# Prompt attention: transpositions by diagonal coefficient matrices, two steps behind the scores, and two moved transfers

### What is the reference?

```python
p_c = masked_softmax(s_c, m_c)
o_c = jnp.einsum('bghqn,bngd->bqghd', p_c.astype(vc.dtype), vc)
...
p_s = masked_softmax(s_s, m_s)
o_s = jnp.einsum('bghqk,bgqkd->bqghd', p_s.astype(vs.dtype), vs)
...
p_w = masked_softmax(s_w, m_w)
o_w = jnp.einsum('bghqk,bkgd->bqghd', p_w.astype(v_win.dtype), v_win)
g = gates.reshape(B, Tq, NSA_KV_GROUPS, NSA_HPG, 3)
o = g[..., 0:1] * o_c + g[..., 1:2] * o_s + g[..., 2:3] * o_w
...
def swiglu_ffn(x, w_in, w_out):
    g, u = jnp.split(x @ w_in, 2, axis=-1)
    return (jax.nn.silu(g) * u) @ w_out
```

### What does the change do?

A block P of probabilities is no longer scaled and then transposed. GpSimd makes a diagonal matrix D of 128x128 for each group, identity times reciprocal row sum times gate, and TensorE multiplies: the transpose of P times D. Only the compressed step is still scaled and transposed. The scaling of window blocks by ScalarE and the product of reciprocal and gate on VectorE are gone. TensorE transposes step k - 2 and multiplies step k - 3; the copies of VectorE and ScalarE move with it. The page loads for the first three samples, which GpSimd issued ahead of the steps, are issued one after each window step. In the feed-forward output stage the fetch of the parked hidden part, with its wait, moves from ahead of the first weight loads of step 1 to behind them.

```diff
-        sp.wait_ge(late_st, 16 * QUADS)
-        sp.dma_start(hid3[:, 2:KF, HT:NT], park1).then_inc(late_back_, 16)
     def late_back(sp):
         sp.dma_start(c.xTf[:, 5 * NT:], park[:, 5 * NT:]).then_inc(back[2], 16)
+        sp.wait_ge(late_st, 16 * QUADS)
+        sp.dma_start(hid3[:, 2:KF, HT:NT], park1).then_inc(late_back_, 16)
...
+    diag = [[c.xTf[:, 6144 + (2 * n + g) * P:6144 + (2 * n + g + 1) * P] for g in range(2)] for n in range(4)]
...
                     pe.wait_ge(scaled, k + 1)
-                    if kind == "w":
-                        pe.wait_ge(wscaled, scaled_by_scalar[k])
...
-                            src = pc[:, n, :] if kind == "c" else buf(k, g)[:, n * P:(n + 1) * P]
-                            mm = pe.transpose(turn_bank(k, x)[:, m * P:(m + 1) * P], src, const(c, "ident"))
+                            out = turn_bank(k, x)[:, m * P:(m + 1) * P]
+                            if kind == "c":
+                                mm = pe.transpose(out, pc[:, n, :], const(c, "ident"))
+                            else:
+                                mm = pe.matmul(out, buf(k, g)[:, n * P:(n + 1) * P], diag[slot(k)][g], start=True, stop=True, skip_group_check=True)
...
-                for k in range(NK + 4):
+                for k in range(NK + 3):
                     if k < NK:
                         scores(k)
-                    if 4 <= k:
-                        products_of(k - 4)
-                    if 3 <= k < NK + 3:
-                        turns_of(k - 3)
+                    if 3 <= k:
+                        products_of(k - 3)
+                    if 2 <= k < NK + 2:
+                        turns_of(k - 2)
...
-                        settle(dve.reciprocal(rc[slot(k)], rsum[slot(k)]))
-                        dve.tensor_tensor(coef[slot(k)], rc[slot(k)], gates_of(t, i, 1 if kind == "s" else 2), ALU.mult).then_inc(cf, 1)
+                        dve.reciprocal(rc[slot(k)], rsum[slot(k)]).then_inc(cf, 1)
...
-                def scale(k):
-                    if steps[k][1] != "w":
-                        return
-                    act.wait_ge(cf, k + 1)
-                    n = count(k) * P
-                    act.activation(buf(k, 1)[:, 0:n], buf(k, 1)[:, 0:n], ACT.Copy, scale=coef[slot(k)][:, 1:2]).then_inc(wscaled, 1)
...
-                for b in range(3):
-                    samples.pages(pool, b)
+                early_pages = [(b, n) for b in range(3) for n in range(NPG)]
...
-                        n = count(k) * P
-                        for g in range(2 if kind == "s" else 1):
-                            ins = pool.tensor_scalar(buf(k, g)[:, 0:n], buf(k, g)[:, 0:n], coef[slot(k)][:, g:g + 1], None, ALU.mult)
+                        o = t * 3 + i * 48 + (1 if kind == "s" else 2)
+                        for g in range(2):
+                            ins = pool.tensor_scalar(diag[slot(k)][g], const(c, "ident"), rc[slot(k)][:, g:g + 1], gates[:, o + 24 * g:o + 24 * g + 1],
+                                                     ALU.mult, ALU.mult)
                     ins.then_inc(scaled, 1)
+                    if kind == "w" and early_pages:
+                        samples.page(pool, *early_pages.pop(0))
```

More of the change, by code:

```diff
@@ L1299, in first_back, with late_back @@
         sp.dma_start(park1[:, 2 * last:2 * last + 2, :], X(end)).then_inc(late_st, 16)
+    def late_back(sp):
+        sp.dma_start(c.xTf[:, 5 * NT:], park[:, 5 * NT:]).then_inc(back[2], 16)
         sp.wait_ge(late_st, 16 * QUADS)
         sp.dma_start(hid3[:, 2:KF, HT:NT], park1).then_inc(late_back_, 16)
-    def late_back(sp):
-        sp.dma_start(c.xTf[:, 5 * NT:], park[:, 5 * NT:]).then_inc(back[2], 16)
     out_stage(c, ow, out_w, 1, hid3, (0, 1, 2, 3), p, after, back, first_back, late_back, ((early_back, 64), (late_back_, 16)), carried)
@@ L3020, in sample_loads, with page @@
     win_d = c.io["cache_nsa_win"][0].rearrange("b (n p) k g d -> b p n (k g d)", p=P)
+    def page(pool, b, n):
+        place = pool.value_load(c.pages[0:1, b * NPG + n:b * NPG + n + 1], min_val=0, max_val=NPHYS - 1)
+        pool.dma_start(d.kv[b][:, n, :], pool_d[ds(place, 1), :, 256:512].rearrange("o p f -> p (o f)")).then_inc(d.kl[b % 3], 16)
     def pages(pool, b):
         for n in range(NPG):
-            page = pool.value_load(c.pages[0:1, b * NPG + n:b * NPG + n + 1], min_val=0, max_val=NPHYS - 1)
-            pool.dma_start(d.kv[b][:, n, :], pool_d[ds(page, 1), :, 256:512].rearrange("o p f -> p (o f)")).then_inc(d.kl[b % 3], 16)
+            page(pool, b, n)
     def window(sp, b):
         sp.dma_start(d.wn[b], win_d[b]).then_inc(d.wl[b % 3], 16)
-    d.pages, d.window = pages, window
+    d.page, d.pages, d.window = page, pages, window
     return d
@@ L3058, in prompt_attention @@
     small = take(c, 4 * 16 + 3 * 16)
-    nmax, rsum, rc, coef = [[small[:, 16 * n + 2 * m:16 * n + 2 * m + 2] for m in range(8)] for n in range(4)]
+    nmax, rsum, rc = [[small[:, 16 * n + 2 * m:16 * n + 2 * m + 2] for m in range(8)] for n in range(3)]
     cmax, csum, ccoef = [small[:, 64 + 16 * n:64 + 16 * (n + 1)] for n in range(3)]
@@ L3118, in ring @@
         return pts[ring_of[k, x] % RING]
-    scaled_by_scalar = {}
-    for k in range(NK):
-        scaled_by_scalar[k] = sum(steps[m][1] == "w" for m in range(k + 1))
     with ExitStack() as ctx:
-        low_ready, sc0, sc1, mx0, mx1, ex0, ex1, cst, cf, scaled, wscaled, tr, kv, ka, multiplied, od = sems(
+        low_ready, sc0, sc1, mx0, mx1, ex0, ex1, cst, cf, scaled, tr, kv, ka, multiplied, od = sems(
             nc, ctx, c, "masks_ready", "scores0_done", "scores1_done", "maxima0_ready", "maxima1_ready", "probs0_ready", "probs1_ready",
-            "chain", "coefficients", "probs_scaled", "window_probs1_scaled", "group_turned", "group_kept_vector", "group_kept_scalar",
+            "chain", "coefficients", "scales_ready", "group_turned", "group_kept_vector", "group_kept_scalar",
             "group_multiplied", "output_kept")
@@ L3201, in turns_of @@
                     pe.wait_ge(scaled, k + 1)
-                    if kind == "w":
-                        pe.wait_ge(wscaled, scaled_by_scalar[k])
-                        if i == 0:
-                            for x in range(2):
-                                group_kept(step_of_c[t], x)
+                    if kind == "w" and i == 0:
+                        for x in range(2):
+                            group_kept(step_of_c[t], x)
                     pe.nop(nofuse=True)
@@ L3252, in settle @@
                     dve.wait_ge(cst, chain[0])
-                def gates_of(t, i, br):
-                    o = t * 3 + i * 48 + br
-                    return gates[:, o:o + 25:24]
                 def maxima(k):
@@ L3311, in _ @@
                 dve.memset(pc[:, :, :].rearrange("p i (g n) -> p i g n", g=2)[:, :, :, NCMP:DH], 0.0).then_inc(low_ready, 1)
-                for k in range(NK + 3):
+                for k in range(NK + 2):
                     if k < NK:
@@ L3316, in _ @@
                         coefficients(k - 1)
-                    if 3 <= k:
-                        keep(k - 3)
+                    if 2 <= k:
+                        keep(k - 2)
             @block.scalar
@@ L3360, in output @@
                         act.activation(c.xn[:, t, i * P:(i + 1) * P], bank(c, 7)[:, 0:P], ACT.Copy).then_inc(od, 1)
-                for k in range(NK + 4):
+                for k in range(NK + 3):
                     if k < NK:
                         exps(k)
[L3365 to L3370, removed]
+                    if 3 <= k:
+                        output(k - 3)
+                    if 2 <= k < NK + 2:
+                        keep(k - 2)
             @block.gpsimd
             def _(pool):
-                for b in range(3):
-                    samples.pages(pool, b)
+                early_pages = [(b, n) for b in range(3) for n in range(NPG)]
                 for k in range(NK):
```

### What does the profiler show before the change?

One profiled execution on the slowest core, in us unless ns is written; L12 is line 12 of the kernel. 1 busy time (PEld: TensorE's weight loads), 2 busy tenths in 40 slices (PEclk: granted clock), 3 DMA queues, 4 the chain that ended last, 5 costly groups with the idle time before them and its releaser, 6 DMA issues. The chain is left out here.

```text
span 3831.8 us, 53203 instructions
## 1 busy us (share of the span) xinstructions
PE 3643.2 (95%) x19730; PEld 2813.0 (73%) x19730; DVE 2207.3 (58%) x3476; ACT 1006.2 (26%) x2225; POOL 1733.0 (45%) x1501
## 2 busy tenths in 40 slices
PE   8999999998899999989999889989989999999999
PEld 5777777776678888878868656666667788887787
DVE  4666566666356555566642136666655655556566
ACT  3334443334211111100001025556541111111001
POOL 0121111211237998934422126656533399996342
PEclk9999999999799999999999989999999999999999
DMA  4111111111331221252333310000033212115322
GB/s 157 29 45 40 34 40 29 44 40 27 100 105 56 68 76 64 78 186 83 81 113 73 85 40 1 2 1 1 1 114 98 81 52 75 66 57 174 117 76 85
DMA packets 298385, 258.03 MB, mean 67 GB/s; under 512 B 30362, under 2 KB 274195, under 8 KB 296147
## 3 DMA queue, kind: packets, MB, share of 16 engines
q1 hardware_dynamic: 292484, 248.42, 21.1%
q0 software_dynamic: 2048, 5.25, 0.5%
q10 hardware_dynamic: 3650, 1.64, 0.2%
HBM read 208.25 MB, written 51.08 MB: 68 GB/s over the span
## 5 line engine op out<-in xcount | busy, mean ns | idle before, releaser
L1716 PE MATMUL ps<-xn,work 128*128 128x363 f32 (+1 forms) x1536 | 545.2, 473 | 1.3 <-ACT work L1984 1.1
L387 PE MATMUL ps<-work 128*128 128x272 f32 x1676 | 404.9, 398 | 27.6 <-DVE work L475 10.9
L3387 POOL TENSOR_SCALAR work<-work 128x640 f32<-128x640 f32 (+4 forms) x192 | 313.6, 1642 | 196.9 <-DVE work L3288 196.5
L387 PEld LDWEIGHTS ps<-work 128*128 128x128 f32 x1676 | 321.7, 193 | 100.3 <-issue 33.5
L930 PE MATMUL ps<-work 128*128 128x272 f32 x1360 | 367.2, 392 | 0.0
L930 PE MATMUL ps<-xT,work 128*128 128x272 f32 x1280 | 340.6, 394 | 9.2 <-POOL work L1233 9.2
L1716 PEld LDWEIGHTS ps<-xn,work 128*128 128x128 f32 x1536 | 258.6, 190 | 95.0 <-issue 8.6
L930 PE MATMUL ps<-xn,work 128*128 128x272 f32 x1280 | 319.8, 392 | 0.0
L662 POOL TENSOR_TENSOR xT<-xT,work 128x272 f32<-128x272 f32 x96 | 192.4, 2016 | 239.8 <-DVE work L521 156.8
L930 PEld LDWEIGHTS ps<-work 128*128 128x128 f32 x1360 | 258.4, 190 | 53.3
L2447 POOL TENSOR_TENSOR xT<-xT,consts 128x512 f32<-128x512 f32 x96 | 125.6, 1319 | 377.0 <-DVEq L2269 325.3
(11 more groups left out here) (474 smaller groups left out, 6724.8 us busy)
## 6 DMA issues: line engine op xcount, KB each, us to landing
work<-in_ffn_w_in_dram SPq DMA_DIRECT2D x160, 256.0 KB, 3.3
xn<-in_ffn_w_out_dram SPq DMA_DIRECT2D x46, 704.0 KB, 4.7
work<-in_gdn_w_in_dram SPq DMA_DIRECT2D x32, 512.0 KB, 4.2
work<-in_ffn_w_out_dram SPq DMA_DIRECT2D x18, 704.0 KB, 4.7
ffn_parked_hidden_late<-work SPq DMA_DIRECT2D x20, 544.0 KB, 2.9
work<-ffn_parked_hidden_late SPq DMA_DIRECT2D x2, 5440.0 KB, 19.7
ffn_parked_residual<-xT SPq DMA_DIRECT2D x2, 4352.0 KB, 14.0
work<-in_gdn_w_out_dram SPq DMA_DIRECT2D x32, 256.0 KB, 3.0
```

The costliest lines, as they stand in the source:

```text
L387: mm = pe.matmul(acc(n, a), w[:, k, :], t[:, k, :], start=(first and k == 0), stop=(k == hk - 1), skip_group_check=True)
L1716: mm = pe.matmul(unit_acc(u, m), w[j % 2][:, k, :], c.xn[:, k, o:o + cnt], start=(k == 0), stop=(k == KD - 1))
L3387: ins = pool.tensor_scalar(buf(k, g)[:, 0:n], buf(k, g)[:, 0:n], coef[slot(k)][:, g:g + 1], None, ALU.mult)
```

### What were the times without the change?

| what | value |
| --- | --- |
| median of three runs | 3842.27 us |
| profiled execution: its own time / span | 3833.41 us / 3831.8 us |
| TensorE / VectorE / ScalarE / GpSimd busy, whole span | 95% / 58% / 26% / 45% |
| busy in 2400 to 2500 us: TensorE | 92.15 us |
| the same: VectorE / ScalarE / GpSimd | 61.86 / 57.92 / 58.69 us |
| busy in 2500 to 2600 us: TensorE | 90.30 us |
| granted TensorE clock in those two | 0.97 and 0.98 of full |
| first and last start of score matmuls (line 3187) | 2268.0 us and 2800.3 us |
| fetch of the parked hidden part, 5,440 KB, twice | 19.7 us to landing |

### What was predicted before the run?

The prediction took TensorE as the limit of prompt attention, busy 90 to 92 us of every 100. Its terms, 116 - 33 - 2 - 1 = 80 us more, gave 3842 + 80 = 3922 us, range 3892 to 3952 us.

### Faster or slower?

New time over old: 1.0116, so slower.

The kernel after takes 3886.01 us (median of four runs, 3882.72 to 3887.40) against 3841.04 us (four runs, 3837.71 to 3844.18): 45 us more, a ratio of 1.0116 with a 95% interval of 1.0098 to 1.0133. It is 1.2% slower.

What follows compares the result with a forecast made beforehand.

Steps and rivals of the forecast that it cites:

- This step of the prediction: Prompt attention, TensorE: each of 1,056 diagonal fp32 matmuls makes a second pass of 0.11 us, adding 116 us.
- What the longer turns gave back: Prompt attention: extra passes ahead of the wait fill nearly all 30.7 us for exponentials and some kept-group waits: 33 us.
- The first step that failed: Feed-forward output fetch and attention page loads: moving them competes with nothing TensorE waits for long; 1 us saved.
- The second step that failed: Prompt attention: two steps empty the pipeline about 2 us earlier; removed GpSimd, ScalarE and VectorE work saves nothing on the path.

### Why the direction was right and the size wrong

**What made the kernel slower: an ordinary fp32 matmul leaves two records (two passes, in the words of the prediction) where a transposition leaves one, and takes twice the time.** This step of the prediction was right, in kind and in size. The prediction took 0.11 us more for each of 1,056 blocks, 116 us; a block went from 0.115 to 0.233 us. After the change the blocks leave 2,112 records and TensorE spends 123.5 us more on turning blocks (269.77 + 9.59 us against 155.84). With nothing but this second pass put into the kernel before (multiplication with the identity in place of the transposition) the kernel took 3921.7 us against 3839.35, 82.4 us more; with the transposition put back into the changed kernel, its factor left out, it took 3801.7 us, 82.7 us less than the changed kernel, each taken against the runs of before made beside it. The Trainium skill, page "FP8 and Floating Point Precision", section "TensorE Precision Notes", says that true fp32 takes four passes through the array. By the Trainium skill, page "TensorE: Matmul & The Clock Gate", section "Back-to-back issue gap", the gap of a matmul of 128 columns is about 56 ns in isolation and about 81 ns in a stream with weight loads. Estimates from these two pages are 4 x 56 = 0.22 us and 4 x 81 = 0.32 us for a block; the measured 0.233 us agrees with the first. That four passes stand behind the two records of a block is shown by no run here.

**What the longer turns gave back was also right.** The prediction set 33 us of waits against the 116, because the transpositions stand ahead of the wait for exponentials. With the second pass alone, idle time in prompt attention fell by 30.7 us, and the waits for exponentials, by chance also 30.7 us before, fell to 6.6 us. Predicted net of these two terms 83 us, measured 82.4. That they agree to 1 us is luck: in the trace the sum is 107.8 us more busy less 30.7 idle in attention, and 8.1 us more in the two stages behind it, which ran at 0.90 and 0.96 of the clock in place of 1.00 and 0.99. Those 8 us were not foreseen.

**The first step that failed: "the moved hidden transfer and the page loads compete with nothing that TensorE waits for long", 1 us.** The hidden transfer is the fetch of the parked half of the hidden part, in the feed-forward output stages. With the moved fetch alone the kernel took 3821.9 us against 3839.35: 17.5 us less. The fetch of 5,440 KB stood in the same queue ahead of the weights of the next step. Two weight loads behind it took 15.29 us to issue in place of 1.41, VectorE waited 10.73 us for a weight load, and TensorE 6.50 us for VectorE; then the clock was 0.62 for 11 us and 22 matmuls took 8.33 us in place of 5.20. The second feed-forward stage has the same in smaller size: it is 7.0 us shorter after, the first 9.9 us. Both waits could be read in the trace before: the row "PE ps L387 <- DVE work L475: 10.9, 2, 6.5" (10.9 us in two waits) is the third of TensorE's waits by total time. It names VectorE and not a transfer; the prediction doesn't mention it. The page loads, in the same term, held attention up too, as said below.

**The second step that failed: two steps in place of three bring 2 us, and the scaling taken off GpSimd and ScalarE and VectorE's small product "lie off the path".** Fetch and second pass apart, the changed attention, page loads included, saves 20.2 us: 3821.87 us with the moved fetch alone against 3801.66 us for the changed kernel with its transpositions put back. Putting three steps back into the changed kernel cost about 10 us (3894.5 us, 55.2 more than its before, where the changed kernel had 45.0), 7.2 us by the profiled spans. The traces show two more ways in which time came back:

- The twelve page loads stood ahead of the first compressed step on GpSimd. They ran from 2263.24 to 2276.87 us, while the coefficients were ready at 2273.19 us: 3.7 us late. The first turn (transposition) came 15.9 us after the first mask matmul with them there, and 11.3 us without, in two kernels that both had one pass; with three steps and the loads moved it was 11.1 us, so it isn't the lag. It comes 4.6 us sooner.
- Less idle and a higher clock go together. With the same matmuls TensorE was busy 486.3 us at 0.99 of the clock in place of 497.6 us at 0.96. A wait of 1.8 us at the start of a head pair comes seven times in the kernel before; five times the clock of the next ten or so us was 0.81 or 0.82, with score matmuls of up to 2.08 us in place of 1.13. In the changed kernel with its transpositions put back the wait is 1.67 us, and the clock behind it was 1.00 all seven times.

**The sum.** Second pass +82.4, fetch -17.5, the rest -20.2: +44.7 us, where 45.0 were measured. The forecast had +83, -1 and -2. So the main cause of the loss was named and sized correctly, and the two savings beside it were 35 us too small: the fetch by 16.5 us, the changed attention by 18.2 us. The agreement to 0.3 us is luck: each term has an interval of about 5 us to either side, and the parts don't add exactly. In the profiled runs the second pass makes attention 74.8 us longer in the old order of work (553.9 to 628.7 us) and 84.2 us in the new one (532.9 to 617.1), where two kernels with the same attention code differ by 2.3 us (551.6 and 553.9). With two passes the rest of the change shortens attention by 11.6 us (628.7 to 617.1), of which 6.4 us are the lag and 4.9 us the earlier first turn; little is left there for the lighter engines. How the saving with only one pass (21.0 us of attention) divides between the lag, the lighter engines and the page loads stays open: they weren't tried one by one there. What moved the clock in attention and behind it was seen in the granted clock and not isolated.

### What carries over to other kernels?

To fold a scale into a transposition, count TensorE's records first: in fp32 the block went from 0.115 to 0.233 us, and on the engine that limits the stage this cost 82 us for 1,056 blocks. Everything that the change gave back in attention, the scaling taken off GpSimd and ScalarE included, was 20 us. Follow a wait of the limiting engine back through the engine that released it: behind VectorE stood a weight load behind a 5,440 KB transfer, and moving that transfer alone gives 17.5 us (3821.9 us against 3839.4). Price a bundle part by part: the changed kernel with the transpositions kept took 3801.7 us, but it leaves the scale out; what it would take with the scale applied elsewhere was not measured.

### What did the runs show of the hardware that was not expected?

- The stage behind prompt attention, with the same work, ran at 0.90, 0.90 and 0.94 of the clock and took 74.6, 74.7 and 72.2 us in the three kernels with two passes (TensorE busy 600 to 604 us of 617 to 629 in attention); in the three with one pass it ran at 1.00 and took 69.3 to 69.5 us. That the busier attention is the cause is not shown.
- Equal waits had different ends. In the kernel before, the waits that end at 2561.42 and at 2629.35 us are both 1.80 us long, and the matmul groups in the 9 us ahead of them are the same. After the first the granted clock was 0.82, so part of the stretch ran at 1.2 GHz; after the second it was 1.00, all of it at 2.4 GHz (windows of all engines):

```profile
2561.30:2571.00 9.70, 9.13 (x64) 5.64 (x66) 7.05 (x18) 6.07 (x17) 6.39 (x6) 0.82 0.00 1
2629.30:2639.00 9.70, 9.08 (x75) 6.03 (x76) 7.93 (x18) 6.29 (x17) 7.83 (x7) 1.00 0.01 3
```

  So neither the length of the wait nor this work ahead of it decided it. What did stays open.
- The Trainium skill, page "TensorE: Matmul & The Clock Gate", section "Part 4: PE-mode transpose", says that the full clock doesn't engage for transpositions. The traces of this case don't agree for transpositions mixed with other matmuls: the changed kernel with all 1,120 transpositions put back had a mean granted clock of 0.99 in attention, like the one with 64. The kernel before, also with 1,120, had 0.97, with stretches at 1.00. Transpositions alone were not run.
- Behind the 5,440 KB transfer the issue of the next loads on the same queue took long, not only their landing: two loads took 15.29 us of the queue's issue time behind it and 1.41 us ahead of it, and with the fetch moved three loads behind it took 20.60 us.
